# Copying the down weights to bf16 in eleven pieces in the mixing stage, instead of in two halves in the attention stage

### What is the reference?

```python
D_MODEL = 1024; SEQ = 2048; D_FF = 2816        # 22 tiles of 128 rows

proj = x @ w_in[layer]                          # q, k, v (3 dilation groups), ssm input, gate logits
# per dilation group: rotary, dilated causal attention; the groups are merged by their denominators
y_attn = attn.reshape(bsz, s, ATTN_WIDTH) @ w_attn_br[layer]
y_s = s5_ssm(u, ...)                            # complex diagonal scan, 32 groups, 64 states each
glu = jax.nn.gelu(y_s) @ w_glu[layer]
y_s = glu[..., :SSM_WIDTH] * jax.nn.sigmoid(glu[..., SSM_WIDTH:])
y_ssm = y_s @ w_ssm_br[layer]
gates = jax.nn.sigmoid(gate_logits + b_gate[layer])
mixed = gates[..., 0, :] * y_attn + gates[..., 1, :] * y_ssm
mix_out = mixed @ w_out[layer]
h = layer_norm(DN_ALPHA * x + mix_out, ln1_g[layer], ln1_b[layer])
ff = (jax.nn.silu(h @ w_ff_gate[layer]) * (h @ w_ff_up[layer])) @ w_ff_down[layer]
x = layer_norm(DN_ALPHA * h + ff, ln2_g[layer], ln2_b[layer])
```

### Which lines change?

The two copies of the down weights, issued in attention iterations 4 and 5 (11 of 22 tiles each), are gone. Eleven copies of two tiles each are issued by GpSimd in the first three chunks of the mixing, after steps 3, 5, ... 23 of its 32 steps. The wait ahead of the first `Wdn` load counts eleven transfers (176) in place of two (32). Nothing else changes.

```diff
@@ def copies(it), GpSimd, attention stage
             for kk in {1: (0, 1), 2: (2, 3, 4, 5), 3: (6, 7, 8, 9), 4: (10,)}.get(it, ()):
                 e.dma_start(out=ffb[kk], in_=w_ff_d[kk]).then_inc(d_cf, 16)
-            if it >= 4:
-                fsl = slice(11 * (it - 4), 11 * (it - 3))
-                e.dma_start(out=fdb[:, fsl, :], in_=w_fd_d[:, fsl, :]).then_inc(d_cd, 16)
@@ def pool_mix(e), GpSimd, mixing
+    FD_COPIES = (3, 5, 7, 9, 11, 13, 15, 17, 19, 21, 23)
+
                 if n < 2:
                     load_wg(6 + n)
+
+                if n in FD_COPIES:
+                    fsl = slice(2 * FD_COPIES.index(n), 2 * FD_COPIES.index(n) + 2)
+                    e.dma_start(out=fdb[:, fsl, :], in_=w_fd_d[:, fsl, :]).then_inc(d_cd, 16)
                 if n == 2:
                     load_x_rows(e, 0)
                     load_x_rows(e, 1)
@@ def sp_program(e), SyncE, ahead of the first Wdn load
-        e.wait_ge(d_cd, 32)
+        e.wait_ge(d_cd, 176)
```

### What does the profiler show before the change?

One profiled execution on the slowest core, in us unless ns is written; L12 is line 12 of the kernel. 1 busy time (PEld: TensorE's weight loads), 2 busy tenths in 40 slices (PEclk: granted clock), 3 DMA queues, 4 the chain that ended last, 5 costly groups with the idle time before them and its releaser, 6 DMA issues.

```text
span 1407.1 us, 20710 instructions; the slowest of 8 cores (1386.2 to 1407.1 us)
## 1 busy us (share of the span) xinstructions
PE 1195.5 (85%) x7528; PEld 613.2 (44%) x7528; DVE 682.1 (48%) x954; ACT 419.2 (30%) x534; POOL 361.2 (26%) x368
## 2 busy tenths in 40 slices
PE   3889879798689971449999999699999999999994
PEld 2654454545355630234444444344444444444442
DVE  5687748586756555553226444355241142233223
ACT  3570242433443334222223333224121112112111
POOL 4103635343444430002121515023030020011002
PEclk9999999999989955579999999799999999999997
DMA  9636969485926293895333634547354236316002
GB/s 170 151 114 140 122 120 116 81 111 115 124 42 74 41 166 126 209 288 137 131 104 105 225 120 158 187 150 254 121 189 156 90 91 226 133 61 209 30 15 75
DMA packets 42291, 185.59 MB, mean 132 GB/s; under 512 B 5232, under 2 KB 14192, under 8 KB 31600
## 3 DMA queue, kind: packets, MB, share of 16 engines
q0 software_dynamic: 12912, 66.62, 27.2%
q1 hardware_dynamic: 29280, 117.64, 25.6%
HBM read 193.73 MB, written 58.70 MB: 179 GB/s over the span
## 4 chain that ended last, share of the span: by engine, by line
PE 68%; DVE 10%; DMA 9%; issue 4%; POOL 4%; ACT 3%; DVEq 0%; POOLq 0%; ACTq 0%; SPq 0%
PE ps L1045 21%; PE ps L1064 11%; PE ps L763 9%; PE ps L974 8%; PE ps L809 5%; DMA EQ<-escr 3%; PE ps L1014 3%; DMA xin<-x 3%; DMA MQ<-mscr 2%; PE ps L989 2%; PE ps L984 2%; DMA XJ<-x 2%; PE ps L777 2%; PE ps L795 2%; PE ps L959 2%
## 5 line engine op out<-in xcount | busy, mean ns | idle before, releaser
L1045 PE MATMUL ps<-xT,WF 128*128 128x512 bf16 x1408 | 307.9, 381 | 0.4 <-ACT SG L1252 0.2
L1045 PEld LDWEIGHTS ps<-xT,WF 128*128 128x128 bf16 x1408 | 138.3, 98 | 168.7 <-issue 5.3
L763 PE MATMUL ps<-xT,WB 128*128 128x512 bf16 x768 | 190.8, 397 | 0.0
L688 DVE TENSOR_TENSOR AT<-ps,SG 128x512 bf16<-128x512 f32 x88 | 60.9, 692 | 212.1 <-PE ps L1045 200.3
L1064 PE MATMUL ps<-Wdn,AT 128*128 128x512 bf16 x704 | 154.1, 382 | 4.6 <-DVE AT L688 3.4
L1400 POOL TENSOR_TENSOR PRE<-PRE,LN 128x1024 f32<-128x1024 f32 x16 | 37.5, 2344 | 362.3 <-DVE PRE L673 362.3
L1342 POOL TENSOR_SCALAR_AFFINE_SELECT PB<-PB 128x512 bf16<-128x512 bf16 x150 | 101.1, 691 | 112.4 <-ACT PB L1100 112.4
L1100 ACT ACTIVATE PB<-ps 128x512 bf16<-128x512 f32 (+1 forms) x96 | 80.3, 836 | 159.3 <-PE ps L777 158.5
L1252 ACT ACTIVATE SG<-ps 128x512 f32<-128x512 f32 x88 | 52.6, 598 | 223.3 <-PE ps L1045 217.9
L974 PE MATMUL ps<-xT,WG 128*128 128x512 bf16 x512 | 115.7, 379 | 0.0
L763 PEld LDWEIGHTS ps<-xT,WB 128*128 128x128 bf16 x768 | 73.4, 101 | 83.4 <-issue 15.6
(11 more groups left out here) (161 smaller groups left out, 1436.4 us busy)
## 6 DMA issues: line engine op xcount, KB each, us to landing
WF<-ffb SPq DMA_DIRECT2D x44, 1024.0 KB, 6.8
WG<-gtb SPq DMA_DIRECT2D x24, 512.0 KB, 3.5
ffb<-w_ff POOLq DMA_DIRECT2D x11, 1024.0 KB, 41.1
MQ<-mscr SPq DMA_DIRECT2D x4, 2560.0 KB, 22.3
WB<-w_qkv POOLq DMA_DIRECT2D x6, 1536.0 KB, 15.2
XJ<-x POOLq DMA_DIRECT2D x16, 512.0 KB, 3.8
hscr<-HT POOLq DMA_DIRECT2D x16, 512.0 KB, 4.0
XJ<-hscr SPq DMA_DIRECT2D x16, 512.0 KB, 5.2
```

The source lines that it names most:

```text
L688: e.tensor_tensor(out=AT[:, f, :], in0=PS[1 + 2 * (f % 2)], in1=SG[:], op=ALU.mult).then_inc(v_at, 1)
L763: ins = e.matmul(PS[bank], lhsT=WB[it % 2][:, kt, off:off + 128], rhs=xT[:, kt, tc * 512:(tc + 1) * 512], start=(kt == 0), stop=(kt == NKT ...
L1045: ins = e.matmul(PS[2 * (f % 2) + which], lhsT=WF[kk % NWS][:, kt, which, (f % 2) * 128:(f % 2) * 128 + 128], rhs=xT[:, kt, qt * 512:(qt + ...
```

### How fast was the old version?

| | |
|---|---|
| time, median of 3 runs | 1412.72 us (1408.65 to 1527.7) |
| profiled execution: its own time, its span | 1408.67 us, 1407.1 us |
| cores of that execution | 1386.2 to 1407.1 us, granted TensorE clock 0.925 to 0.935 |
| TensorE, VectorE, ScalarE, GpSimd busy | 85%, 48%, 30%, 26% |
| chain of waits: TensorE, VectorE, DMA | 68%, 10%, 9% |
| GpSimd's queue (q0), SyncE's queue (q1) | 66.62 MB, 27.2% of the DMA engines; 117.64 MB, 25.6% |
| the two issues of `fdb<-w_ff_down` | at 432.7 and 493.8 us |
| the first `MQ` and `EQ` load issued | at 491.8 and 492.1 us |
| 495 to 520 us: TensorE busy, clock, DMA share | 18.08 of 25 us, 0.55, 1.05 |
| 700 to 740 us: the same | 40.00 of 40 us, 1.00, 0.29 |

### Faster or slower?

New time over old: 1.0034, so close to no change.

With the change the kernel took 1416.18 us (median of 20 runs, lowest 1411.52) against 1409.82 us before (20 runs, lowest 1406.74). The ratio is 1.0034, with a 95% interval of 1.0020 to 1.0048: slightly slower, where slightly faster was forecast.

What follows compares the result with a forecast made beforehand. The prediction took the kernel to be held up, where the change acts, by the EQ transfer sharing the engines with the copy. It summed 1412.7 - 9.6 + 4 = 1407 us, between 1395 and 1418.

Steps and rivals of the forecast that it cites:

- The gain: Start of the scan: without the copy beside its loads, VectorE starts 8.6 us sooner and TensorE's 0.95 us wait goes, 9.6 us together.
- the chain's 41.70 us on EQ: Start of the scan: the chain stands on the EQ load until 533.8; without the copy, EQ was expected well before 520.
- The bound by the end of attention: Start of the scan: state matmuls behind the last attention iteration run until 525.4, so VectorE can start at most 8.6 us sooner.
- The price: Mixing stage: the pieces cost 2 us of new wait in each of two output projections, 4 us.
- its own two terms: Whole kernel: 9.6 us won at the scan's start and 4 us lost in the mixing stage.
- 6.8 us for a piece: Mixing stage: a 512 KB piece is 1/5.5 of an old half, so 37.5 / 5.5 = 6.8 us.
- 3.8 us for a row: Output projections: a load of x rows takes 3.8 us and follows the matmuls closely.
- the two pieces right ahead of the rows: Mixing stage: two of eleven pieces stand ahead of an output projection's x rows in the same queue; 2 us per projection.
- The other side: Mixing stage: pieces slow the gate and x loads of every chunk, cost 20 us, and the time is 1423 us.
- the six buffers: Mixing stage: the gates' weight loads are six buffers deep and hide the other pieces.
- the first half of the copy: Attention iteration 4: this half delays nothing that the prediction could see.

### Why was the prediction wrong?

**The main cause.** The change is slower because the last four of its eleven pieces run in the third chunk of the mixing stage, where GpSimd's queue also carries four stores of h (512 KB each), and together they keep the 16 DMA engines busy until the second output projection is under way. The rows of x that this projection needs then land late. With all eleven pieces, the second projection takes 21.8 us in place of 12.1 us (means of the cores, from VectorE's first use of a row to its last); with only the last four in the mixing it takes 22.0 us and the kernel is not faster (ratio 1.0022, interval 0.9986 to 1.0057); with only the first seven there it takes 12.1 us on every core and the kernel is 0.50% faster than before (1402.57 us).

**The gain was right.** The prediction said that the copy delays the loads for the scan, that the chain's 41.70 us on EQ would not be won in full since attention runs in the same time, and that 9.6 us would be. With the copy issued earlier in the attention stage and no piece in the mixing, the kernel took 1400.82 us, 0.67% or 9.4 us less than before (5.6 to 13.1). The bound by the end of attention held: from the issue of EQ to the scan's first product it is 32.4 us on all eight cores after the change, while EQ lands 11.8 to 15.0 us after its issue. Before, it was 37.3 to 41.9 us, so the gain is 4.9 us on one core and 9.5 on another, 7.5 on the mean. The core with 9.5 is the slowest one, from which the prediction read its 9.6. That 9.4 came out in the kernel's time is closer than could be foreseen: the metric takes the slowest core, and on the mean of the eight cores the runs that the ratio counts gained 5.7 us (1400.0 to 1394.3). After the change, 5.8 us of the 7.5 are left at the first gate product: the loads of that profiled execution were issued 1.2 us later, and another 0.5 us is lost on the way.

**The price was the step that failed.** The prediction gave 4 us for the pieces: 2 us of new wait in each of the first two projections. In the traces of the profiled executions the first projection lost 0.7 us on the mean of the cores and the second 9.7 us. With 9.7 + 0.7 = 10.4 us in place of 4, a gain of 5.8 us at the first gate product is more than given back. In the kernel's time, the ratios with all pieces (1.0034) and with none in the mixing (0.9933) lie 14 us apart. The sum also began at 1412.7 us, a median of three runs; twenty runs give 1409.8, from which its own two terms make 1404 us. Three things were wrong in that term:

- It took 6.8 us for a piece (37.5 us for a half, divided by 5.5) and 3.8 us for a row as fixed prices. They hold in the second chunk: three pieces and the rows there land in 5.4 and 4.1 us in the kernel with the first seven pieces alone. (The first two pieces, at 660 and 670 us, took 11.5 and 10.0 us there, and nothing on the chain waited.) These are its DMA issues from 700 to 750 us:

```profile
WG<-gtb SPq DMA_DIRECT2D x5, 512.0 KB, 3.3
XJ<-x POOLq DMA_DIRECT2D x4, 512.0 KB, 4.1
fdb<-w_ff_down POOLq DMA_DIRECT2D x3, 512.0 KB, 5.4
```

- They do not hold in the third chunk. These are the DMA issues of the kernel after the change from 785 to 815 us, with the busy share of the engines in 40 slices (tenths) and that of GpSimd's queue (q0):

```profile
DMA  8979989989999899899599999999897210004970
...
q0 software_dynamic: 1233, 4.46, 66.4%
...
XJ<-x POOLq DMA_DIRECT2D x3, 512.0 KB, 11.7
hscr<-HT POOLq DMA_DIRECT2D x2, 512.0 KB, 12.2
fdb<-w_ff_down POOLq DMA_DIRECT2D x2, 512.0 KB, 15.8
```

and those of the kernel before, in the same stage, from 792 to 822 us:

```profile
DMA  7779008689600005770089303592039700000000
...
q0 software_dynamic: 864, 3.15, 29.5%
...
XJ<-x POOLq DMA_DIRECT2D x4, 512.0 KB, 3.7
hscr<-HT POOLq DMA_DIRECT2D x2, 512.0 KB, 3.2
```

  Before, the engines fall idle between transfers, and a store is through in 3.2 us. After, they are at 7 to 9 tenths in nearly every slice until the rows are in, and each transfer takes about three to four times as long (the piece against the 5.4 us of the second chunk). The stores of h were in the diff's own function, and in the sum they were missing.

- It took the place in the queue for the cause, and looked at the two pieces right ahead of the rows. With the rows issued from ScalarE's queue, where nothing stood ahead of them, the second projection still took 20.9 us and a row 12.3 us. With the same eleven pieces placed after steps 3, 5, 6, 8, 9, 11, 12, 16, 17, 18 and 19, none right ahead of the rows, it took 17.8 us. What counts is how much is under way when the rows are issued. The Trainium skill, "DMA: Bandwidth & Descriptors", section "Issuing engines are not separate DMA queues", says that transfers from any issuing engine end up on the same 16 engines and interleave; by that rule a queue of its own gives a row no bandwidth of its own, and the trace agrees with its 12.3 us.

**The other side was half seen.** The strongest way to a slower kernel was said to be that gate loads and rows are slowed in every chunk, for 20 us. The gate loads never stood in the chain: from the first gate product to the first use of a row, both kernels need 92.4 us on every core, and behind it no wait of TensorE ahead of a gate product is put down to a gate load, though in the third chunk these loads took 10.4 to 13.2 us on the slowest core after the change. So the six buffers hid the pieces, as the prediction said. The rows were slowed in earnest in one chunk.

**What stays open.** The part from the last gate product on took 3.5 us longer after the change (82.5 to 86.0 us on the mean of the cores). With no piece in the mixing at all it took 84.9 us, so most of it does not come from the pieces. Before, the cores differ there from 80.1 to 86.9 us and come to it at times 17 us apart; after the change they come to it at most 7 us apart, and the chain of the slowest core has a wait of 20.37 us for a row there (19.71 us before). Whether cores that arrive together slow each other's loads was not tested. The EQ loads were issued no earlier with the first half of the copy gone (at 492.7 us on the mean of the cores, 491.5 before), so it delayed nothing that shows, as the prediction said. It also stays open whether the shared thing in the third chunk is the engines' own rate or the memory. Of the third chunk's other traffic, moving 2 MB of feed-forward weights out of it brought about 1.5 us, so that is a small part. The share of the stores was not tested.

### What carries over to other kernels?

A transfer that is moved off one critical wait must be priced where it lands, by all that is under way there: add up the DMA share and the other transfers of that stretch, stores too, and ask which transfer behind them has little slack. In this kernel a stretch in which the engines still fell idle took seven more pieces at a cost of 0.3 us, and the next one, with four stores, turned four pieces into 10 us. Putting the endangered load into another queue did not protect it; moving the bulk transfer to a stretch in which nothing on the chain waited for a load (here earlier attention iterations) did, though the DMA share there was 0.83 to 0.87 (core 5, 415 to 482 us).

### What did the runs show of the hardware?

- A copy of 2 tiles (512 KB as bf16) landed in 5.4 us (median of three) in a stretch where the engines still fell idle, and in 15.8 us beside stores and rows; a 512 KB row load went from 3.7 to 12.3 us although nothing stood ahead of it in its queue.
- With a 2816 KB copy issued within 2 us of them, the loads of MQ (2560 KB) and EQ (1024 KB) landed in 27.9 and 41.7 us; without it, in 11.8 and 14.4 us.
- The wait of VectorE went down only to where compute had set a bound: 32.4 us from the issue of EQ to the first product on all eight cores, whichever time the load took (11.8 to 15.0 us).
